# Attention scores on the four quadrants of TensorE, with keys kept in two forms

## Chip, cores, metric

One Trainium2 chip (trn2), 8 cores, one program on all of them. The metric is the device time of the slowest core in microseconds (us). The median of 3 runs of the kernel before is 768.72 us (767.96 to 770.18).

## The reference, cut to what matters

One decoder layer on 512 tokens of 2048 features, in float32, in three steps: token mixing, cross attention to 256 memory tokens, SwiGLU. The change lies in the mixing. A combined projection gives queries, keys and values of 32 heads of 64 features in three groups, each with its own rule of which keys a query sees:

```python
def hybrid_mixer(a, w_in, sinks, gain_a, gain_b, gain_c, w_out):
    proj = a @ w_in
    qa, ka, va, qb, kb, vb, qc, kc, vc = jnp.split(proj, offsets, axis=-1)
    ...
    oa = sliding_window_sink_attn(...)   # 8 heads, 2 key heads, window 128
    ob = _merge(moba_attn(...))          # 8 heads, causal here (2 blocks of 256)
    oc = _merge(dilated_mixture_attn(...))  # 16 heads, three dilations
    y = jnp.concatenate([rmsnorm(oa, gain_a), rmsnorm(ob, gain_b), rmsnorm(oc, gain_c)], axis=-1)
    return y @ w_out
```

In each, scores are q.k / 8 plus a bias by distance, then a softmax over the keys, then the probabilities times the values.

## The kernel before, in words

Each core owns 64 of the 512 tokens (`OWN`) and computes keys and values of all tokens that they may see. Weights come as a stream of units of 128x2048 float32 (1 MB) in a fixed order, `PLAN` (line 76), into a ring of 24 slots of SBUF; SyncE's queue issues each unit's DMA (lines 418 and 420) as soon as TensorE has freed its slot (`w_used`). Units of kind "k", "v", "mk" and "mv" are split into a high and a low part in float32r by ScalarE (line 488, or 469 by quarters) and VectorE (line 686, or 682), and multiplied as three float32r products (`product`, lines 928 to 930). Units of kind "q", "out", "gate", "up", "down" are multiplied as float32 with 64 columns of own tokens as weights (lines 1057, 1063, 1076), each pair of products going to the two halves of PSUM's partitions.

The 32 heads of the mixing are worked as 16 attentions of two heads each, numbered n = 0 to 15: n 0 to 3 (A) see 256 keys, 4 to 7 (B) 512, 8 to 15 (C) 384 (`mixer_keys`, line 43). A unit ("k", n) gives the keys of attention n, features of head 0 on partitions 0 to 63, of head 1 on 64 to 127, in bank 4 or in banks 0 and 1 in turn (A has one key unit for all four).

`HOST` (line 106) says beside which unit an attention runs; attention n stands in the unit of the next attention's keys. Every engine walks `PLAN` in the same order, and each unit has four parts t = 0 to 3. On TensorE, `after` does for a hosted attention: behind part 0 `scores(n)` (line 941), behind part 2 `turn(n)` (transposes of the probabilities, line 934), behind part 3 `mix(n)` (line 955, for n below 12). VectorE in such a unit does, in this order: `scale_queries(c)` if the unit follows the last of four "q" units (`TURN_Q`, line 112), `softmax(n)` (line 718), the low part of the next split unit (line 686), `output(n)` (line 742), `keys` of the unit (line 744, which waits for the unit's last product). ScalarE does the exponentials (line 531) and copies the turned probabilities from bank 7 to `pT` (line 541).

The scores of one attention are one float32 product with 128 weight columns: `q_diag` (two buffers of 128x128) holds the 64 queries of head 0 in its upper left quadrant and those of head 1 in its lower right, with zeros beside them. So both heads' scores, on all 128 partitions, come from one product over the 128 features, half of whose weights are zeros. GpSimd writes the two quadrants for every attention (line 452), once `scored` of the attention two before is set. In bank 6 the scores wait for softmax(n), which sets `neg_ready` when it has read them:

```python
def scores(n):
    s, w = n % 2, mixer_keys(n)
    pe.wait_ge(q_diag_done, n + 1)
    pe.wait_ge(k_done, k_index(n) + 1)
    if n:
        pe.wait_ge(neg_ready, n)
    mm(ps[:, 6, :w], q_diag[:, s, :], k_buf[k_index(n) % 2][:, :w], start=True, stop=True).then_inc(scored, 1)
```

`keys(n)` is one VectorE operation from PSUM to `k_buf` (line 750), times the norm of each key. At unit ("k", 12) VectorE has other work between `output` and `keys`: two reciprocals and a spread of a norm (lines 695 and 700).

Of the kernel before, what the change touches and what calls it, by code (L numbers as in the profile page):

```python
# [14 lines left out]
ALU = mybir.AluOpType  # L15
AX_X = mybir.AxisListType.X

P = 128
# [10 lines left out]
WIDE = 512  # L29
# [12 lines left out]

def mixer_keys(n):
    return 256 if n < FIRST_B else 512 if n < FIRST_C else 384


def head_slot(n):

    return n + 4 if n < FIRST_B else n - 4 if n < FIRST_C else n
# [167 lines left out]
def build(nc, x_own, x_keys, rows, mem, stream, gains, final_gain, sinks, bias_table, identity, pairs, out):  # L217
    with ExitStack() as ctx:
        def sb(name, shape, dt=F32):
            return ctx.enter_context(nc.sbuf_tensor(name, shape, dt))  # L220

        def sem(name):
            return ctx.enter_context(nc.semaphore(name))
# [12 lines left out]
        pT = sb("pT", [P, WIDE])  # L236
        bias = sb("bias", [P, 2, SEQ])
        k_odd = sb("k_odd", [P, SEQ])
        q_diag = sb("q_diag", [P, 2, P])
        chunk = sb("chunk", [P, HALF])  # L240
        rstd_key = sb("rstd_key", [P, SEQ])
        rstd_tok = sb("rstd_tok", [P, 2 * OWN])
# [55 lines left out]

        rstd_mem_row = v_a[:, :, :].rearrange("p a n -> p (a n)")
        km = bias[:, :, :].rearrange("p a (h n) -> p (a h) n", n=MEM_LEN)  # L300
        xqT = q_diag[:, :, :].rearrange("p a (h n) -> p (a h) n", n=OWN)
        xo_in = tiles(chunk[:, :])
        silu, g_tok = probs, pT
        gT = [bias[:, s, :] for s in range(2)]
# [18 lines left out]
        def half_of(half):  # L323
            return slice(half * OWN, (half + 1) * OWN)
# [8 lines left out]
        def value_bank(group, b):  # L333
            return ps[:, 7, tile_of(b)] if group == V_A else ps[:, V_BANKS[group][b], :]

        def pT_of(n):
            return pT_c1[:, n - FIRST_C1, :] if n >= FIRST_C1 else pT[:, :mixer_keys(n)]

# [3 lines left out]
        def per_token(ap, count):  # L342
            return ap.unsqueeze(1).broadcast_to([P, count, OWN])
# [17 lines left out]
        va_copied, va_turned, c0_scaled = sem("va_copied"), sem("va_turned"), sem("c0_scaled")  # L361
        v_by_act, v_by_dve = sem("v_by_act"), sem("v_by_dve")
        q_copied, q_turned, q_ready = sem("q_copied"), sem("q_turned"), sem("q_ready")
        k_done, q_diag_done = sem("k_done"), sem("q_diag_done")
        scored, neg_ready, exp_done, probs_ready = sem("scored"), sem("neg_ready"), sem("exp_done"), sem("probs_ready")
        turned, pT_done, mixed, out_copied = sem("turned"), sem("pT_done"), sem("mixed"), sem("out_copied")
        scaled_done = sem("scaled_done")
# [59 lines left out]
        @block.gpsimd  # L427
        def _(pool):
            nc.gpsimd.memset(eps, EPS)
            nc.gpsimd.memset(q_diag[:, :, :], 0.0)  # L430
            nc.gpsimd.memset(ones[:, :], 1.0).then_inc(consts_set, 1)
            pool.wait_ge(consts_set, 1)
            for i in range(4):
                pool.wait_ge(a_lo_done, 4 * i + 4)
                nc.gpsimd.tensor_tensor(own[:, 4 * i:4 * i + 4, :], hi_quarter[i][:, :, :OWN].bitcast(F32),
                                        lo_quarter[i][:, :, :OWN].bitcast(F32), ALU.add).then_inc(own_ready, 1)

            pool.wait_ge(norm_ready, N_KEY)
            pool.wait_ge(v_by_act, V_BY_ACT[V_C0])
            pool.wait_ge(v_by_dve, V_BY_DVE[V_C0])  # L440
            for b in range(len(V_BANKS[V_C0])):
                last = nc.gpsimd.tensor_scalar(values_c0[:, b, :], values_c0[:, b, :], rstd_col[:, b:b + 1], None, ALU.mult)
            last.then_inc(c0_scaled, 1)
            pool.wait_ge(c0_scaled, 1)
            for n in range(ATTENTIONS):
                s, p = n % 2, head_slot(n)
                pool.wait_ge(q_ready, n // 4 + 1)
                if n >= 2:
                    pool.wait_ge(scored, n - 1)
                for head in range(2):  # L450
                    at = half_of(head)
                    last = nc.gpsimd.tensor_copy(q_diag[at, s, at], heads[at, p, :])
                last.then_inc(q_diag_done, 1)

        @block.scalar
        def _(act):
# [206 lines left out]
        def _(dve):  # L663
            steps = [0]

            def settle(last):
                steps[0] += 1
                last.then_inc(dve_step, 1)
                dve.wait_ge(dve_step, steps[0])
# [42 lines left out]
            def scale_queries(c):  # L712
                dve.wait_ge(q_turned, c + 1)
                at = Q_SLOT[c]
                nc.vector.scalar_tensor_tensor(heads[:, at:at + 4, :], tiles(ps[:, 5, HALF:]), MIX_SCALE,
                                               per_token(rstd_key[:, :OWN], 4), ALU.mult, ALU.mult).then_inc(q_ready, 1)

            def softmax(n):
                s, w = n % 2, mixer_keys(n)
                with_sink = n < FIRST_B  # L720
                dve.wait_ge(bias_landed[s], 16 * (n // 2 + 1))
                dve.wait_ge(scored, n + 1)
                if n:
                    dve.wait_ge(turned, n)
                first = sink[:, n:n + 1] if with_sink else LOWEST
                settle(nc.vector.tensor_tensor_reduce(probs[:, :w], ps[:, 6, :w], bias[:, s, :w], 1.0, first, ALU.add,
                                                      ALU.max, row_max[s][:, 0:1]))
                last = nc.vector.tensor_scalar(neg_max[s][:, 0:1], row_max[s][:, 0:1], -1.0, None, ALU.mult)  # L728
                if with_sink:
                    settle(last)  # L730
                    last = nc.vector.tensor_scalar(sink_arg[s], neg_max[s][:, 0:1], first, None, ALU.add)
                last.then_inc(neg_ready, 1)
                dve.wait_ge(exp_done, n + 1)
                if with_sink:
                    settle(nc.vector.tensor_tensor(row_sum[s][:, 0:1], row_sum[s][:, 0:1], sink_exp[s], ALU.add))
                settle(nc.vector.reciprocal(row_inv[s][:, 0:1], row_sum[s][:, 0:1]))
                nc.vector.tensor_scalar(probs[:, :w], probs[:, :w], row_inv[s][:, 0:1], None, ALU.mult)\
                    .then_inc(probs_ready, 1)
# [5 lines left out]
            def keys(n):  # L744
                w, i = mixer_keys(n), k_index(n)
                dve.wait_ge(w_used, AT["k", n] + 1)
                if i > 1:

                    dve.wait_ge(scored, FIRST_B if i == 2 else n - 1)
                nc.vector.tensor_tensor(k_buf[i % 2][:, :w], ps[:, k_bank(n), :w], rstd_key[:, :w], ALU.mult)\  # L750
                    .then_inc(k_done, 1)

            def gained(first, count):

# [169 lines left out]
        def _(pe):  # L924
# [14 lines left out]
                pe.wait_ge(v_by_dve, V_BY_DVE[group])  # L939

            def scores(n):
                s, w = n % 2, mixer_keys(n)
                pe.wait_ge(q_diag_done, n + 1)
                pe.wait_ge(k_done, k_index(n) + 1)
                if n:
                    pe.wait_ge(neg_ready, n)
                mm(ps[:, 6, :w], q_diag[:, s, :], k_buf[k_index(n) % 2][:, :w], start=True, stop=True).then_inc(scored, 1)  # L947

            def turn(n):
                pe.wait_ge(probs_ready, n + 1)  # L950
# [4 lines left out]
            def mix(n):  # L955
                pe.wait_ge(pT_done, n + 1)
                values_ready((V_A, V_B, V_C0, V_C1)[n // 4])
                if FIRST_C <= n < FIRST_C1:
                    pe.wait_ge(c0_scaled, 1)
                if n and n <= FIRST_C1:  # L960
                    pe.wait_ge(out_copied, n)
                at = max(n - FIRST_C1, 0) * OWN
                v, p, blocks = values(n), pT_of(n), mixer_keys(n) // P
                for b in range(blocks):
                    for head in range(2):
                        half = half_of(head)
                        last = mm(ps[half, 4, at:at + OWN], v[:, b, half], p[:, b * P + head * OWN:b * P + (head + 1) * OWN],  # L967
                                  start=b == 0, stop=b == blocks - 1)
                last.then_inc(mixed, 1)

# [266 lines left out]
def bias_tables(np, core):  # L1237
    own, order = token_order(np, core)
    dist = own[:, None] - order[None, :]
    causal = dist >= 0  # L1240
    count_a = causal & (dist < 128)
    count_c = (causal & (dist <= 128)).astype(int) + (causal & (dist % 4 == 0)) + (causal & (dist % 16 == 0))

    def table(slope, count):
        value = np.log(np.maximum(count, 1).astype(np.float64)) - np.float64(slope) * dist
        return np.where(count > 0, value, NEG).astype(np.float32)

    def slopes(n):
        return (2.0 ** (-8.0 * np.arange(1, n + 1) / n)).astype(np.float32)

    a, b, c = slopes(8), slopes(8), slopes(16)
    two_of = [((a[n], a[n + 4]), count_a) for n in range(4)]
    two_of += [((b[2 * n], b[2 * n + 1]), causal) for n in range(4)]
    two_of += [((c[2 * n], c[2 * n + 1]), count_c) for n in range(8)]
    return np.concatenate([np.concatenate([table(s, count)[:, :mixer_keys(n)] for s in two])
                           for n, (two, count) in enumerate(two_of)], axis=1)


# [107 lines left out]
```

## Time and profile before

| | us |
|---|---|
| median of 3 runs | 768.72 |
| the profiled execution | 769.25 |
| its span (core 5, the slowest) | 767.5 |
| spans of the 8 cores | 756.8 to 767.5 |
| TensorE busy | 653.6 (85%) |
| VectorE busy | 175.5 (23%) |
| ScalarE busy | 155.3 (20%) |
| GpSimd busy | 18.4 (2%) |

The granted clock of TensorE is 0.989 to 0.997 of full speed on all cores. In the rows, PE is a product on TensorE, PEld its weight load, DVE VectorE, ACT ScalarE, POOL GpSimd, SP SyncE; L947 is line 947 of the kernel before. A float32 product stands in the trace as two records, a float32r one as one. The chain is the work that ended last, followed back from the last instruction; its pieces are start, duration, what, and do not overlap, so their durations add up to time. In the timeline the durations of TensorE include its pipeline and overlap; there the starts tell.

### The profile page before, as it was taken

To read this page: it belongs to the slowest core of one execution; us is meant where nothing else is said; L and a number is where in the kernel's file an instruction comes from. 1 tells how busy PE (TensorE), PEld (TensorE's weight loads), DVE (VectorE), ACT (ScalarE), POOL (GpSimd) and SP (SyncE) were. 2 spreads that over 40 slices of the span, in tenths; PEclk is the share of its full clock that TensorE was granted. 3 is DMA by queue.
4 is the path that set the end of the run, shared out by engine and by line. 5 is a ranking of instruction groups with operands and counts; after the bars stand their busy time and mean duration, and the time that the engine had idled before them with its cause. 6 is when DMAs were issued, how large, how long until landed. Compare 5 with 4: busy or idle time off the path is not lost.

```text
span 767.5 us, 8109 instructions; the slowest of 8 cores (756.8 to 767.5 us)
## 1 busy us (share of the span) xinstructions
PE 653.6 (85%) x3462; PEld 389.9 (51%) x3462; DVE 175.5 (23%) x287; ACT 155.3 (20%) x235; POOL 18.4 (2%) x46
## 2 busy tenths in 40 slices
PE   7799999999999999999999999667666665766666
PEld 6587877777998776886953333111111111212311
DVE  2576322332445332464421000000000000000001
ACT  3672332231324111454432000000000000000001
POOL 0001200000000000000000000000000000000000
PEclk9999999999999999999999999999999999999999
DMA  7999987335448699999999999999999999999995
GB/s 159 298 332 327 333 313 242 129 124 219 163 172 332 229 315 306 323 333 317 338 345 345 338 330 340 346 336 351 327 342 343 341 336 342 345 340 338 336 345 209
DMA packets 37476, 229.82 MB, mean 299 GB/s; under 512 B 4416, under 2 KB 6208, under 8 KB 11712
## 3 DMA queue, kind: packets, MB, share of 16 engines
q1 hardware_dynamic: 34416, 222.18, 85.2%
q10 hardware_dynamic: 3024, 7.12, 3.1%
q8 instruction: 27, 0.44, 0.2%
q14 instruction: 9, 0.07, 0.0%
HBM read 228.76 MB, written 0.52 MB: 299 GB/s over the span
## 4 chain that ended last, share of the span: by engine, by line
PE 55%; DMA 41%; SPq 2%; ACT 1%; DVE 0%; issue 0%; ACTq 0%
DMA slot_raw<-stream 41%; PE ps L928 12%; PE ps L930 11%; PE ps L929 11%; PE ps L1057 6%; PE ps L1076 5%; PE ps L1063 5%; PE ps L947 1%; PE ps L934 1%; SPq L390 1%; SPq L418 1%; PE ps L967 1%; PE ps L1000 0%; PE ps L1192 0%; PE ps L974 0%
## 5 line engine op out<-in xcount | busy, mean ns | idle before, releaser
L1076 PE MATMUL ps<-slot_raw,own 128*64 128x512 f32 x640 | 152.2, 613 | 51.0 <-DMA slot_raw<-stream 50.8
L928 PE MATMUL ps<-slot 128*128 128x512 f32 (+2 forms) x480 | 180.4, 376 | 8.4 <-DVE slot L682 8.3
L930 PE MATMUL ps<-slot 128*128 128x512 f32 (+2 forms) x480 | 170.7, 356 | 0.0
L929 PE MATMUL ps<-slot 128*128 128x512 f32 (+2 forms) x480 | 170.5, 355 | 0.0
L1076 PEld LDWEIGHTS ps<-slot_raw,own 128*64 128x64 f32 x640 | 42.8, 140 | 158.8 <-DMA slot_raw<-stream 84.2
L1057 PE MATMUL ps<-slot_raw,bias 128*64 128x512 f32 x352 | 85.0, 607 | 36.3 <-DMA slot_raw<-stream 36.3
L928 PEld LDWEIGHTS ps<-slot 128*128 128x128 f32 x480 | 90.9, 189 | 27.9 <-DVE slot L682 10.3
L929 PEld LDWEIGHTS ps<-slot 128*128 128x128 f32 x480 | 91.0, 190 | 11.3 <-issue 1.0
L930 PEld LDWEIGHTS ps<-slot 128*128 128x128 f32 x480 | 90.8, 189 | 10.6
L912 DVE SCALAR_TENSOR_TENSOR pT<-ps,small,probs 128x512 f32<-128x512 f32 (+1 forms) x6 | 4.2, 707 | 312.8 <-PE ps L1076 263.8
L1057 PEld LDWEIGHTS ps<-slot_raw,bias 128*64 128x64 f32 x352 | 22.9, 136 | 93.9 <-DMA slot_raw<-stream 57.2
L1063 PE MATMUL ps<-slot_raw,own 128*64 128x256 f32 x448 | 51.3, 381 | 9.2 <-DMA slot_raw<-stream 9.2
L682 DVE TENSOR_TENSOR slot<-slot_raw,slot 128x512 fp32r<-128x512 f32 x60 | 41.2, 694 | 43.6 <-ACT slot L469 43.6
L469 ACT ACTIVATE slot<-slot_raw 128x512 fp32r<-128x512 f32 x60 | 37.6, 630 | 47.6 <-PE ps L930 38.7
L686 DVE TENSOR_TENSOR slot<-slot_raw,slot 128x2048 fp32r<-128x2048 f32 x19 | 43.6, 2294 | 8.1 <-ACT slot L488 8.1
L1063 PEld LDWEIGHTS ps<-slot_raw,own 128*64 128x64 f32 x448 | 31.3, 137 | 27.2 <-DMA slot_raw<-stream 10.0
L488 ACT ACTIVATE slot<-slot_raw 128x2048 fp32r<-128x2048 f32 x19 | 36.4, 1915 | 42.6 <-PE ps L930 33.8
L643 ACT ACTIVATE probs<-ps,small 128x512 f32<-128x512 f32 (+1 forms) x6 | 3.9, 654 | 185.0 <-PE ps L1076 152.0
L650 ACT ACTIVATE bias<-ps 128x512 f32<-128x512 f32 (+1 forms) x6 | 3.4, 562 | 126.7 <-PE ps L934 126.7
L1057 PE MATMUL ps<-slot_raw,own 128*64 128x512 f32 x128 | 28.3, 595 | 0.0
L531 ACT ACTIVATE probs<-probs,small 128x384 f32<-128x384 f32 (+2 forms) x16 | 9.8, 615 | 49.9 <-DVE small L728 49.9
L1057 PEld LDWEIGHTS ps<-slot_raw,own 128*64 128x64 f32 x128 | 8.8, 137 | 17.1 <-issue 17.1
(132 smaller groups left out, 287.8 us busy)
## 6 DMA issues: line engine op xcount, KB each, us to landing
slot_raw<-stream SPq DMA_DIRECT2D x199, 1024.0 KB, 29.7
slot_raw<-stream SPq DMA_DIRECT2D x16, 256.0 KB, 12.4
slot_raw<-x_keys SPq DMA_DIRECT2D x7, 512.0 KB, 14.8
slot_raw<-stream SPq DMA_DIRECT2D x6, 512.0 KB, 16.5
slot_raw<-rows ACTq DMA_DIRECT2D x2, 1024.0 KB, 12.4
bias<-bias_table ACTq DMA_DIRECT2D x8, 192.0 KB, 4.5
bias<-bias_table ACTq DMA_DIRECT2D x4, 256.0 KB, 3.6
slot_raw<-mem SPq DMA_DIRECT2D x2, 512.0 KB, 11.0
```

Source lines behind the costliest of these rows:

```text
L390: sp.dma_start(x_quarter[first // 4][:, at, :], x_keys[first // 4][:, at, :]).then_inc(x_landed[i], 16)
L469: nc.scalar.activation(hi_part(u)[:, quarter(t)], ring(u)[:, quarter(t)], ACT.Copy).then_inc(quarter_hi, 1)
L488: nc.scalar.activation(hi_part(u), ring(u), ACT.Copy).then_inc(w_hi_done, 1)
L531: nc.scalar.activation(probs[:, :w], probs[:, :w], ACT.Exp, bias=neg_max[s][:, 0:1], accum_out=row_sum[s][:, 0:1]).then_inc(exp_done, 1)
L682: nc.vector.tensor_tensor(ring_lo(u)[:, quarter(t)], ring(u)[:, quarter(t)], hi_part(u)[:, quarter(t)].bitcast(F32), ALU.subtract).then_in ...
L686: nc.vector.tensor_tensor(ring_lo(u), ring(u), hi_part(u).bitcast(F32), ALU.subtract).then_inc(w_lo_done, 1)
L928: mm(dst, l_hi, r_hi, start=start, stop=False)
L929: mm(dst, l_hi, r_lo, start=False, stop=False)
L930: return mm(dst, l_lo, r_hi, start=False, stop=stop)
L1057: return mm(ps[half_of(t % 2), 2 + t // 2, :], stationary, ring(v)[:, quarter(t)], start=start, stop=stop)
L1063: last = mm(ps[half_of(half), bank, :HALF], own[:, k, :], ring(v)[:, at:at + HALF], start=k == 0, stop=k == KT - 1)
L1076: return mm(ps[half_of(t % 2), bank, :], own[:, k, :], ring(v)[:, quarter(t)], start=k == 0, stop=k == KT - 1)
```

## The change

- The scores of an attention are four float32 products of 64 features by 64 queries, one for each quadrant: the rows (features on partitions 0 to 63 or 64 to 127) times the columns (output partitions 0 to 63 for head 0, 64 to 127 for head 1). The keys of an attention fall into a near and a far part (`mixer_parts`: 128 and 128, 256 and 256, 256 and 128). Products that read rows 0 to 63 do the near number of keys and write the end of bank 6; those that read rows 64 to 127 do the far number and write the start of bank 7, so that the scores lie in one piece over the border of the banks.
- For that, `keys(n)` writes the keys in two forms with four operations: each head's features on its own partitions for its first part, and on the other head's partitions for the rest. VectorE moves them across partitions on the way out of PSUM.
- `q_swapped` holds the queries of four attentions with the heads' partitions swapped. VectorE writes it with two copies at the end of `scale_queries`, for c > 0 behind a wait for the four scores before. `q_diag`, its memset and GpSimd's copies are gone.
- `scores(n)` waits for `pT_done` of the attention before as well, since half of bank 7 is used; score 0 waits for the A values, which stood in bank 7.
- The order of a head's blocks of keys changes for head 1 (`block_of`): in the bias table, and in the values that `mix` takes.

```diff
+def mixer_parts(n):
+    near = (mixer_keys(n) // P + 1) // 2 * P
+    return near, mixer_keys(n) - near
+
+def block_of(n, head, b):
+    blocks, far = mixer_keys(n) // P, mixer_parts(n)[1] // P
+    return (b + head * far) % blocks
...
-        q_diag = sb("q_diag", [P, 2, P])
+        q_swapped = sb("q_swapped", [P, 4, OWN])
...
+        def scores_of(n):
+            near, far = mixer_parts(n)
+            return ps[:, 6:8, :].rearrange("p a n -> p (a n)")[:, WIDE - near:WIDE + far]
...
-            nc.gpsimd.memset(q_diag[:, :, :], 0.0)
...
-            pool.wait_ge(c0_scaled, 1)
-            for n in range(ATTENTIONS):
-                s, p = n % 2, head_slot(n)
-                pool.wait_ge(q_ready, n // 4 + 1)
-                if n >= 2:
-                    pool.wait_ge(scored, n - 1)
-                for head in range(2):
-                    at = half_of(head)
-                    last = nc.gpsimd.tensor_copy(q_diag[at, s, at], heads[at, p, :])
-                last.then_inc(q_diag_done, 1)
...
+                dve.wait_ge(q_ready, c + 1)
+                if c:
+                    dve.wait_ge(scored, 4 * c)
+                for head in range(2):
+                    last = nc.vector.tensor_copy(q_swapped[half_of(1 - head), :, :], heads[half_of(head), at:at + 4, :])
+                last.then_inc(q_swap_done, 1)
...
-                settle(nc.vector.tensor_tensor_reduce(probs[:, :w], ps[:, 6, :w], bias[:, s, :w], 1.0, first, ALU.add,
+                settle(nc.vector.tensor_tensor_reduce(probs[:, :w], scores_of(n), bias[:, s, :w], 1.0, first, ALU.add,
...
-                nc.vector.tensor_tensor(k_buf[i % 2][:, :w], ps[:, k_bank(n), :w], rstd_key[:, :w], ALU.mult)\
-                    .then_inc(k_done, 1)
+                near, far = mixer_parts(n)
+                def keep(to, dst, head, first, count):
+                    return nc.vector.tensor_tensor(k_buf[i % 2][half_of(to), dst:dst + count],
+                                                   ps[half_of(head), k_bank(n), first:first + count],
+                                                   rstd_key[half_of(head), first:first + count], ALU.mult)
+                keep(0, 0, 0, 0, near)
+                keep(1, 0, 1, 0, far)
+                keep(0, near, 1, far, near)
+                keep(1, near, 0, near, far).then_inc(k_done, 1)
...
             def scores(n):
-                s, w = n % 2, mixer_keys(n)
-                pe.wait_ge(q_diag_done, n + 1)
+                pe.wait_ge(q_swap_done, n // 4 + 1)
                 pe.wait_ge(k_done, k_index(n) + 1)
                 if n:
                     pe.wait_ge(neg_ready, n)
-                mm(ps[:, 6, :w], q_diag[:, s, :], k_buf[k_index(n) % 2][:, :w], start=True, stop=True).then_inc(scored, 1)
+                    pe.wait_ge(pT_done, n)
+                else:
+                    values_ready(V_A)
+                p, k_in = head_slot(n), k_buf[k_index(n) % 2]
+                queries = heads[:, p, :], q_swapped[:, n % 4, :]
+                for other in range(2):
+                    for rows in range(2):
+                        head, count = rows ^ other, mixer_parts(n)[rows]
+                        last = mm(ps[half_of(head), 6 + rows, WIDE - count if rows == 0 else 0:WIDE if rows == 0 else count],
+                                  queries[other][half_of(rows), :],
+                                  k_in[half_of(rows), other * mixer_parts(n)[0]:other * mixer_parts(n)[0] + count],
+                                  start=True, stop=True)
+                last.then_inc(scored, 1)
...
-                        last = mm(ps[half, 4, at:at + OWN], v[:, b, half], p[:, b * P + head * OWN:b * P + (head + 1) * OWN],
+                        last = mm(ps[half, 4, at:at + OWN], v[:, block_of(n, head, b), half], p[:, b * P + head * OWN:b * P + (head + 1) * OWN],
...
+    def in_blocks(t, n, head):
+        return np.concatenate([t[:, block_of(n, head, b) * P:(block_of(n, head, b) + 1) * P]
+                               for b in range(mixer_keys(n) // P)], axis=1)
```

## Rows read from the trace of the kernel before

**Rows 1.** The page: the span in 40 slices of 19.2 us, busy tenths.
```profile
PE   7799999999999999999999999667666665766666
...
DMA  7999987335448699999999999999999999999995
```

**Rows 2.** Stretches of core 5: from:to, length, busy of each engine, clock, DMA share, GB/s.
```profile
250.00:255.00 5.00, 5.00 (x31) 4.91 (x30) 2.79 (x3) 0.81 (x3) 0.00 (x0) 1.00 0.17 41
...
305.00:310.00 5.00, 5.00 (x24) 4.14 (x23) 0.75 (x2) 1.27 (x2) 0.00 (x0) 1.00 0.84 229
...
320.00:330.00 10.00, 10.00 (x48) 8.37 (x47) 5.34 (x10) 4.53 (x10) 0.00 (x0) 1.00 0.98 340
```

**Rows 3.** The chain that ended last: start us, us, what; L947 are the scores.
```profile
87.68 0.43 PE ps L947 x2
...
143.69 0.86 PE ps L947 x2
...
153.25 0.61 PE ps L967 x16
...
199.99 0.65 PE ps L947 x2
207.23 0.50 PE ps L967 x12
...
227.78 6.91 PE ps L1063 x64
...
247.62 0.88 PE ps L947 x2
...
297.94 0.65 PE ps L947 x2
```

**Rows 4.** Timeline around a score of 384 keys: start us, us, engine, line.
```profile
209.68 0.33 PE L930 MATMUL ps<-slot 128*128 128x384 f32 x1
209.68 0.36 PEld L947 LDWEIGHTS ps<-slot_raw,q_diag 128*128 128x128 f32 x2
...
210.67 0.34 PE L929 MATMUL ps<-slot 128*128 128x384 f32 x1
```

**Rows 5.** Timeline around the cross attention's scores, products of 64 columns (L986).
```profile
385.24 0.39 PE L930 MATMUL ps<-slot 128*128 128x512 f32 x1
385.55 0.63 PEld L986 LDWEIGHTS ps<-bias,q_diag 128*64 128x64 f32 x8 [0.35 <-issue]
...
386.91 0.40 PE L929 MATMUL ps<-slot 128*128 128x512 f32 x1
```

**Rows 6.** Timeline of TensorE around the mixing of attention 8, L967.
```profile
206.89 0.34 PE L930 MATMUL ps<-slot 128*128 128x384 f32 x1
...
207.94 0.34 PE L929 MATMUL ps<-slot 128*128 128x384 f32 x1
```

**Rows 7.** Groups of VectorE by line and shape: busy us, mean ns.
```profile
L737 DVE TENSOR_SCALAR probs<-probs,small 128x256 f32<-128x256 f32 x4 | 1.4, 354 | 0.1
...
L700 DVE TENSOR_SCALAR chunk<-ident,small 128x128 f32<-128x128 f32 x2 | 0.5, 285 | 0.0
...
L750 DVE TENSOR_TENSOR slot_raw<-ps,rstd_key 128x256 f32<-128x256 f32 x1 | 0.4, 409 | 0.0
```

**Rows 8.** Timeline of VectorE at the keys of attentions 4 and 9.
```profile
140.93 0.68 DVE L750 TENSOR_TENSOR k_odd<-ps,rstd_key 128x512 f32<-128x512 f32 x1
...
207.78 0.23 DVE L742 COPY tokens<-ps 128x64 f32<-128x64 f32 x1 [2.66 <-PE ps L967]
207.92 0.55 DVE L750 TENSOR_TENSOR slot_raw<-ps,rstd_key 128x384 f32<-128x384 f32 x1
```

**Rows 9.** Timeline of VectorE ahead of score 12.
```profile
246.56 0.48 DVE L700 TENSOR_SCALAR chunk<-ident,small 128x128 f32<-128x128 f32 x2
246.96 0.55 DVE L750 TENSOR_TENSOR k_odd<-ps,rstd_key 128x384 f32<-128x384 f32 x1
```

**Rows 10.** Timeline: the end of softmax 7 on VectorE and its turn on TensorE.
```profile
192.48 0.49 DVE L737 TENSOR_SCALAR probs<-probs,small 128x512 f32<-128x512 f32 x1
...
194.38 0.60 PE L934 MATMUL ps<-ident,probs 128*128 128x128 f32 x4
```

More of the change, by code:

```diff
@@ L300, in build @@
         km = bias[:, :, :].rearrange("p a (h n) -> p (a h) n", n=MEM_LEN)
-        xqT = q_diag[:, :, :].rearrange("p a (h n) -> p (a h) n", n=OWN)
+        xqT = q_swapped[:, :, :]
         xo_in = tiles(chunk[:, :])
@@ L363, in build @@
         q_copied, q_turned, q_ready = sem("q_copied"), sem("q_turned"), sem("q_ready")
-        k_done, q_diag_done = sem("k_done"), sem("q_diag_done")
+        k_done, q_swap_done = sem("k_done"), sem("q_swap_done")
         scored, neg_ready, exp_done, probs_ready = sem("scored"), sem("neg_ready"), sem("exp_done"), sem("probs_ready")
@@ L1254, in bias_tables @@
     two_of += [((c[2 * n], c[2 * n + 1]), count_c) for n in range(8)]
-    return np.concatenate([np.concatenate([table(s, count)[:, :mixer_keys(n)] for s in two])
+    def in_blocks(t, n, head):
+        return np.concatenate([t[:, block_of(n, head, b) * P:(block_of(n, head, b) + 1) * P]
+                               for b in range(mixer_keys(n) // P)], axis=1)
+    return np.concatenate([np.concatenate([in_blocks(table(s, count), n, head) for head, s in enumerate(two)])
                            for n, (two, count) in enumerate(two_of)], axis=1)
```

## The prediction

> **What bounds the kernel now.** I read the page of the slowest core first, then the stretches, then single lines. In its 40 slices the row of TensorE stands at 9 from slice 3 to 25 and at 5 to 7 behind it; the DMA row dips to 3 to 5 in slices 8 to 12 and is full from slice 15 on [rows 1]. So there are two stages: first TensorE sets the pace and the weight ring waits for its slots, later the DMA engines do. Where the first ends decides whether a saving is kept. By stretches the DMA share is 0.17 at 250 to 255 us, still 0.84 at 305 to 310, and 0.98 at 320 to 330 [rows 2]. What TensorE does before some 315 us therefore moves the release of ring slots, and behind it a fixed amount of stream is left at a fixed rate. All sixteen scores start between 87 and 298 us [rows 3], so whatever they cost or save reaches the end one for one. The chain of waits agrees: line 947 stands on it at every score. The profiled execution took 769.25 us (span 767.5), 0.5 over the median of 768.72.
>
> **A score today.** One float32 product is two records. On the chain it takes 0.43 us for 256 keys, 0.86 for 512 and 0.65 for 384, which is its streaming time, for it stands in the same 128x128 form as the products around it: its weights load while the product ahead still streams (LDWEIGHTS at 209.68, when the last product starts), and there is no gap [rows 3, 4]. Check: from line 930 at 209.68 to line 929 at 210.67 is 0.99; two ordinary pitches of 0.173 taken off leave 0.645 [rows 4].
>
> **What four quadrant products cost.** The trace has no 64x64 product. The nearest are products of 64 columns, which use half of the array's columns. They run two side by side: 64 records of 256 columns take 6.91 us on the chain, 0.216 a pair, which is what one record streams alone (a score of 256 keys is two records in 0.43) [rows 3]. A score's four products are eight records. If all four quadrants run side by side, a score is two rounds as long as its wider part: 2 x 0.216 = 0.43 us for 512 and 384 keys (near part 256), 2 x 0.108 = 0.22 for 256 keys (near part 128, half of 0.216).
> To that comes the change of form. The eight records of the cross attention's scores show it [rows 5]: the product ahead starts at 385.24 and the second product behind at 386.91, 1.67 us; less two pitches of 0.23 (the products around are 512 wide there) that is 1.21, where four rounds of 0.216 make 0.86: 0.35 us more. The mixing says the same: with 12 records it spans 206.89 to 207.94, 1.05 [rows 6]; less 2 x 0.173 is 0.70; 16 records take 0.61 us on the chain and 12 take 0.50, so a pair is 0.055 and six are 0.33 [rows 3]: 0.37 are left. One part can be seen: the weight load had waited 0.35 us ("issue") instead of running ahead [rows 5]. Today a score pays none of it.
> So by size:
> - 256 keys (4 scores): 0.35 + 0.22 = 0.57 against 0.43, +0.14 each, +0.56.
> - 512 keys (4): 0.35 + 0.43 = 0.78 against 0.86, -0.08 each, -0.32.
> - 384 keys (8): 0.78 against 0.65, +0.13 each; seven of them +0.91. The eighth comes below.
> Bounds of the unknown: with no price for the change of form the same three lines are -0.21, -0.43 and -0.22; with that price and the four products strictly one after another (eight records in a row) they are +0.8, +1.2 and +1.0. I take the middle because both rows of 64-column work agree on 0.35 and on products side by side.
> The page "TensorE: Matmul & The Clock Gate" of the Trainium skill (Part 3, packing small matmuls) puts the span of tiles that differ in row and column groups at one matmul plus about 4 ns for each further tile; by that the four stand side by side, as I take it, and the rows here show it for two.
>
> **The keys on VectorE.** keys(n) is one operation of 0.41, 0.55 or 0.68 us for 256, 384, 512 keys [rows 7, 8]; it becomes four on 64 partitions. Partitions run side by side, so a piece costs its columns: 256 columns 0.41; 128 columns 0.28 (the nearest 128-wide operation, line 700, takes 0.285) [rows 7]. 384 keys: 2 x 0.41 + 2 x 0.28 = 1.38, and with a gap of some 0.03 us each about 1.5, +0.94; 512 keys 1.76, +1.08; 256 keys 1.2, once. From below, if each piece starts 0.09 early as line 750 does behind line 742 (207.92 against 207.78 + 0.23) [rows 8], 384 keys take 1.1, +0.55. I take the upper end: the pieces hop between the halves of the partitions, which no operation of this trace does, and so the overlap of line 750 is no evidence for them; with the lower end the sum falls by 0.4. By the Trainium skill, "VectorE: DVE Perf Modes" (two Vector instructions with no wait between them), an operation whose start quadrant differs from the last one's is held until that one has finished; by it the pieces do not overlap. No run shows it yet.
> What hides it: for a 384-key block keys start at 207.92 and would end at 209.4; the score's weight load stands at 209.68 [rows 4, 8]. About 0.2 us are left, and if that cover goes, each of scores 8 to 10 adds what is over. For 512 keys 140.93 + 1.76 = 142.7, and the chain has that score at 143.69 [rows 3, 8]: over 0.5 left. One place has no cover: score 12. There reciprocals and the spread of a norm stand ahead of keys(12); they end at 246.96 + 0.55 = 247.51 [rows 9], and the chain has the score at 247.62 with 0.88 us where its like take 0.65 [rows 3]: TensorE already waits for them. All of +0.94 shows there, plus 0.04 (the entry drain falls into the wait): +0.98.
>
> **The swapped queries.** Four times two copies of 64 partitions x 256 join VectorE, at most 0.354 us each by line 737's 256 columns [rows 7]: 0.75 with gaps. They stand ahead of softmax(3), (7) and (11). Their new wait (scored, 4c) is the score that the softmax behind them waits for anyway; queued behind it are the softmax, the split of the next unit's low part and the output copy. At softmax 7 the probabilities were ready at 192.48 + 0.49 = 192.97 and will be at 193.7, and the turn on TensorE starts at 194.38 [rows 10]. The split behind it moves as far and is used a whole unit later; softmax 3 has a longer unit ahead of its turn, softmax 11 the same. Hidden, 0; if that cover goes, only what is over 1.4 us shows.
>
> **The rest.** GpSimd loses its 32 small copies, which lie between two scores and which no score on the chain waits for; 0. Scores now wait for pT_done(n), since bank 7 holds half of them: mix(n-1) has waited for it already up to n = 12, and behind that four units of the output projection lie between the copy and the score; 0. Score 0 also waits for v_a, which is copied in the unit before; 0. Softmax reads the same number of columns, across two banks; value blocks and bias table only change order; DMAs are the same in number and size: 0.
>
> **Sum.** +0.56 - 0.32 + 0.91 + 0.98 = +2.1 us. On the profiled execution that is 771.4, on the median 768.72 + 2.1 = 770.9, slower by 0.28%. A measurement of this kernel can tell about 0.3% (2.3 us) from no change, so the forecast stands at the edge of that bound.
>
> **Rivals.**
> 1. **The quadrants join without a gap**: the 0.35 us belongs to the 64-column form, not to leaving the 128x128 one. Then -0.21 x 4 - 0.43 x 4 - 0.22 x 7 = -4.1, and score 12 at +0.94 - 0.22 = +0.7: -3.4, 765.3. The point of decision is 0.35 us against the saving of 0.2 to 0.4: the total turns faster when a change of form costs less than about 0.2. Against it speak both [rows 5, 6]; for it, that no row shows this form. The Trainium skill's "TensorEngine Tiling (Array Packing)" (Tiling Modes, key properties) says that changing the mode drains the engine, which would decide against this rival. Chance 0.15.
> 2. **Only two run side by side**: two rounds of two, four half-rounds a score. 256 keys: 4 x 0.108 + 0.35 = 0.78, +0.35; 512 keys: 1.21, +0.35; 384 keys: 1.21, +0.56. Sum 1.4 + 1.4 + 4.5 + 0.9 = +8.2, 776.9. For it: rows show pairs, never four. Chance 0.14.
> 3. **The halves of the rows take turns altogether**: 4 x 0.8 + 4 x 1.2 + 8 x 1.0 + 0.9 = +16.9, 785.6. This is also the case in which the change does not do what it says. Chance 0.06.
>
> **How the numbers follow.** The forecast's case has 0.65; its own range is 769 to 773.5: the lower end with keys that overlap and entries that are half hidden by the wait, the upper with 0.3 us more at scores 8 to 10 and 0.05 more at each first round, for twice as many weight loads. It splits at 771.0 about evenly, 0.33 within 0.3% and 0.32 over it. Rivals 2 and 3 give 0.20 slower, rival 1 0.15 faster. Faster 0.15, same 0.33, slower 0.52. The range reaches to rival 1 and to rival 2 and leaves out rival 3 and the tails: 765.0 to 777.5.
>
> **What would show it.** On TensorE, the line of the scores should have 128 records of 64x64; at a 384-key score the product ahead to the second product behind should be 0.35 + 0.78 = 1.13 us (0.99 before; this 0.35 is two ordinary pitches), with the weight load waiting about 0.3 us ahead of it. If it is 0.78, rival 1 holds; 1.55, rival 2. All four first records should start within 0.05 us of each other. VectorE should show four key operations of 0.28 and 0.41 us, about 1.5 us in all, and TensorE idle 1.2 us ahead of score 12 and nowhere else on the path. The prediction is wrong in its frame if the last dip of the DMA share lies well before 300 us, so that late scores cost nothing, or if a score of block 8 to 10 waits for its keys by more than 0.3 us.

## The result and the profile after

Over 20 runs of each, the changed kernel takes 769.16 us (median) and the kernel before 766.44. The ratio is 1.0033, with a 95% interval of 1.0019 to 1.0047: slower by 1.5 to 3.6 us. The forecast was +2.1 us, 0.28%. Its time of 770.9 us stood on the first three runs of the kernel before, whose median (768.72) lies 2.3 us above that of all 20; that is why the measured 769.16 lies 1.7 below it though the change has the size forecast. The profiled execution of the changed kernel took 772.13 us, its span is 770.3 on core 6. Some executions run with one die at a lower clock; the ratios leave them out (each of the two medians above includes one), and so late_from_5 and late_from_5_again in experiment 5 have one time each.

The page of the changed kernel, its span in 40 slices, looks as before [rows 1]: TensorE full up to slice 25, the DMA engines full from slice 15 on.

```profile
PE   8899999999999999999999999666666656766666
...
DMA  8999978428658799999999999999999999999994
```

The scores are now line 979. Their timeline at a score of 384 keys, to be held against [rows 4] (start, duration, engine, line):

```profile
205.85 0.34 PE L953 MATMUL ps<-slot 128*128 128x384 f32 x1
206.12 0.43 PE L979 MATMUL ps<-slot_raw,tokens 64*64 64x256 f32 x2
206.14 0.43 PE L979 MATMUL ps<-slot_raw,q_swapped 64*64 64x256 f32 x2
206.29 0.27 PE L979 MATMUL ps<-slot_raw,tokens 64*64 64x128 f32 x1
206.30 0.27 PE L979 MATMUL ps<-slot_raw,q_swapped 64*64 64x128 f32 x1
206.39 0.38 PE L979 MATMUL ps<-slot_raw,tokens 64*64 64x256 f32 x1
206.40 0.38 PE L979 MATMUL ps<-slot_raw,q_swapped 64*64 64x256 f32 x1
206.71 0.44 PE L951 MATMUL ps<-slot 128*128 128x384 f32 x1
206.99 0.34 PE L952 MATMUL ps<-slot 128*128 128x384 f32 x1
```

The first four records, one for each quadrant, start within 0.02 us. The second records start 0.17 us later for the far part and 0.27 for the near. So all four run side by side, in two rounds. From the product ahead (205.85) to the second one behind (206.99) it is 1.14 us, where the kernel before has 0.99. The load queue shows what is between: it waits ahead of the block and again behind it.

```profile
206.12 0.14 PEld L979 LDWEIGHTS ps<-slot_raw,tokens 64*64 64x64 f32 x2 [0.25 <-issue]
...
206.71 0.19 PEld L951 LDWEIGHTS ps<-slot 128*128 128x128 f32 x1 [0.38 <-issue]
```

The chain that ended last, to be held against [rows 3]: a score of 256 keys is 0.38 (0.43 before), one of 512 keys 0.59 (0.86) and one of 384 keys 0.59 (0.65). Read alone, it would say that every score became shorter. But what a change of form costs (the drain) is booked on the products behind: behind the 384-key score the chain has 0.37 us for a product whose pitch is 0.17. And ahead of score 12 stands an idle stretch of 1.03 us.

```profile
95.79 0.38 PE ps L979 x8
...
140.01 0.59 PE ps L979 x8
...
206.19 0.59 PE ps L979 x6
206.78 0.37 PE ps L951
...
244.15 1.03 issue
245.18 0.66 PE ps L979 x6
```

VectorE's timeline says what that stretch waits for, keys(12), which start at the end of the norm's work and take 1.45 us, where one operation took 0.55 [rows 9]:

```profile
243.23 0.48 DVE L706 TENSOR_SCALAR chunk<-ident,small 128x128 f32<-128x128 f32 x2
243.63 1.45 DVE L767 TENSOR_TENSOR k_odd<-ps,rstd_key 64x256 f32<-64x256 f32 x4
```

**A sharper ruler than the total.** The start of score 0 lies anywhere from 76.7 to 87.5 us on the eight cores of one execution, and the spans differ by 10 us. The stretch from the start of score 0 to the start of score 15 does not: in the timelines it is 210.26 us on all eight cores of the kernel before and 212.42 to 212.45 on all eight of the changed one, +2.2. Here are its ends, the scores' own rows, of the kernel before and of the changed one:

```profile
87.52 0.59 PE L947 MATMUL ps<-slot_raw,q_diag 128*128 128x256 f32 x2
...
297.78 0.81 PE L947 MATMUL ps<-slot_raw,q_diag 128*128 128x384 f32 x2
```

```profile
83.36 0.33 PE L979 MATMUL ps<-slot_raw,tokens 64*64 64x128 f32 x2
...
295.80 0.43 PE L979 MATMUL ps<-slot_raw,tokens 64*64 64x256 f32 x2
```

What lies outside it comes to another 0.14 us: 0.09 by which score 0 starts later behind the product ahead of it, and 0.05 at the end of score 15. I call this the stretch below. It takes part of the kernel alone, so each time it is used it stands beside the ratio of the whole. Between the two stands the mean span, the mean of the eight cores' spans over the executions that a ratio uses: it takes in the whole kernel, and scatters less than the slowest core's time. Where it is given, the figure behind "give or take" is two standard errors.

### The profile page after: what moved, and what is told of

Read it like the earlier page. It is cut to its first block, busy times and chain, and to the rows that moved or that the text cites. A ratio compares the mean times of both kernels' runs of the same rounds, so it can differ in the third digit from the quotient of the medians.

```text
span 770.3 us, 8319 instructions; the slowest of 8 cores (760.4 to 770.3 us)
## 1 busy us (share of the span) xinstructions
PE 652.6 (85%) x3558; PEld 385.1 (50%) x3558; DVE 189.8 (25%) x334; ACT 155.0 (20%) x235; POOL 11.6 (2%) x13
## 4 chain that ended last, share of the span: by engine, by line
PE 52%; DMA 42%; SPq 3%; ACT 1%; DVE 1%; issue 0%; ACTq 0%; DVEq 0%
DMA slot_raw<-stream 42%; PE ps L951 11%; PE ps L953 10%; PE ps L952 10%; PE ps L1093 6%; PE ps L1112 6%; PE ps L1099 4%; SPq L435 2%; PE ps L957 1%; PE ps L979 1%; PE ps L1003 1%; SPq L416 1%; SPq L407 1%; DVE slot L692 1%; ACT slot L494 0%
```

## The experiments

Ratios are to the kernel before, run on the same chip.

**1. The wait at score 12 (keys12_first).** VectorE does keys(12) ahead of the norm's work:

```diff
+                if kind == "k" and step[1]:
+                    keys(step[1])
                 if step == ("k", FIRST_C1):
                     invert(N_AB, rstd_tok[:, :])
                     invert(N_MEM, rstd_mem)
                     spread(chunk, rstd_mem, MB)
-                if kind == "k" and step[1]:
-                    keys(step[1])
```

> The changed kernel with one move: VectorE does keys(12) ahead of the two reciprocals and the spread. Theory (the sum of the prediction): score 12 no longer waits, product ahead to second product behind falls from 2.23 to 1.13 us as at its like, so -1.1 us against the changed kernel and +1.0 against the kernel before, ratio about 1.0013. Rival (the wait at score 12 is hidden by the DMA stage, the loss is all in the change of form): no change against the changed kernel, +2.1 to +2.7 against the kernel before, ratio about 1.003.

Measured: ratio 1.0028 (1.0006 to 1.0050), stretch 211.34 us on the eight cores. The stretch falls by the 1.1 us expected (1.10), and score 12 is now like its like: 245.18 to 246.32, 1.14 us.

```profile
245.18 0.34 PE L953 MATMUL ps<-slot 128*128 128x384 f32 x1
...
246.32 0.34 PE L952 MATMUL ps<-slot 128*128 128x384 f32 x1
```

The ratio can't tell 1.0013 from 1.003, and by itself it lies at the rival's value; this run shows the 1.1 us on TensorE and not in the total (mean span +1.7 us on the kernel before, give or take 0.6, between the two). The two kernels of experiment 3 differ by the same move and ran on the same chip: with it the stretch is 0.75 us shorter and the mean span 1.2 us (763.0 to 761.8, give or take 0.5). So time saved at score 12 does reach the end, and the rival falls.

**2. Is the change of form the price? (forms_in_turn, forms_apart).** Each score is computed three times over, with three full products of 128 columns beside it, once in turn and once sorted.

```diff
+                for _ in range(3):
+                    mm(ps[:, 6, :P], ident[:, :], k_in[:, :P], start=True, stop=True)
...
                     for other in range(2):
                         for rows in range(2):
...
```

In forms_in_turn the four quadrant products stand inside this loop, in forms_apart in a second loop of three behind it.

> The changed kernel, each score three times over, each time with one float32 product of 128x128 by 128 columns ahead of it: full, quadrants, full, quadrants, full, quadrants. The output is the same. Nothing in between waits for a semaphore. Theory (0.35 us is the price of leaving and entering the 128x128 form): against the same work sorted by form, 2 more changes at each of 16 scores, 32 x 0.35 = +11.2 us. Rival (the 0.35 belongs to the semaphore waits at the block's ends or to the first fill, not to the form): within 2 us of the sorted one.

> The same work as the kernel with the forms in turn, sorted: three full products, then three times the quadrants. Streaming time alone: three full products of 0.215 and two more rounds of 0.22 (256 keys) or 0.43 us: 4 x 1.08 + 12 x 1.50 = +22.3 us on the changed kernel, less about 1 hidden in the wait at score 12, so about +24 us on the kernel before, ratio 1.031. With the forms in turn about +35, ratio 1.045.

Measured: ratio 1.0464 (1.0434 to 1.0494) in turn and 1.0324 (1.0279 to 1.0370) sorted, a difference of 1.4% or 10.7 us where 11.2 were expected. The stretch is 244.2 us (on seven of the eight cores; on the eighth the granted clock fell to 0.5 of full speed for a moment between scores 12 and 13, and it is 245.7) against 233.55, 10.65 for 30 more changes: 0.355 us each. The chain at one score of 384 keys, in turn (first fence) and sorted (second; L981 and L982 are the scores, L976 the full product):

```profile
216.27 0.22 PE ps L976 x2
216.49 0.59 PE ps L981 x6
217.08 0.42 PE ps L976 x2
217.50 0.59 PE ps L981 x6
218.08 0.42 PE ps L976 x2
218.50 0.59 PE ps L981 x6
```

```profile
208.03 0.67 PE ps L976 x6
208.69 1.45 PE ps L982 x18
```

The first takes 2.82 us from its start to its end, the second 2.12: 0.70 for two more changes. A full product takes 0.22 behind its own kind and 0.42 behind quadrants; a score 0.59 behind a full product and 1.45 / 3 = 0.48 in a row. No semaphore stands between them, so the rival that put the 0.35 on the waits at the block's ends falls. The sorted kernel lies at +24.8 us on the kernel before, expected +24.

**3. Two narrow blocks side by side (mix_beside, mix_beside_k12).** mix(n-1) moves to right before scores(n), and its output copy ahead of softmax(n):

```diff
                     if t == 0:
+                        if 1 <= n <= FIRST_C1:
+                            mix(n - 1)
                         scores(n)
...
-                    if t == 3 and n < FIRST_C1:
-                        mix(n)
...
                 if v in HOST:
+                    if 1 <= HOST[v] <= FIRST_C1:
+                        output(HOST[v] - 1)
                     softmax(HOST[v])
```

> The changed kernel with mix(n-1) moved from the end of its unit to right before scores(n), so that two blocks of narrow products stand side by side, and output(n-1) ahead of softmax(n). Theory (0.35 us is paid for leaving and entering the 128x128 form, not for the narrow products): 12 of 28 such changes fall away, -4.2 us against the changed kernel, about -2 us against the kernel before, ratio 0.997. Rival (going from 64 columns of all rows to 64x64 costs as much as going from 128x128): two blocks side by side save only the half of each, or nothing, 0 to -2 us against the changed kernel.

> Both moves together. Theory: -4.2 - 1.0 = about -5.2 us against the changed kernel, about -3 against the kernel before, ratio 0.996: the first version that would beat both. Rival (the change of form between the narrow kinds costs as much): about -1 against the changed kernel, ratio 1.001.

Measured: mix_beside 1.0006 (0.9986 to 1.0026), stretch 210.64 to 210.67; with the move of keys(12) 0.9981 (0.9963 to 0.9999), stretch 209.89. Against the changed kernel that is -1.8 us in the stretch, not -4.2, and -2.55 with both moves, where I had expected -5.2 and the rival -1: my expectation missed twice. The timeline of mix_beside shows one reason:

```profile
205.51 0.34 PE L953 MATMUL ps<-slot 128*128 128x384 f32 x1
205.78 0.57 PE L1003 MATMUL ps<-pT,slot_raw 128*64 128x64 f32 x12
206.28 0.43 PE L979 MATMUL ps<-slot_raw,tokens 64*64 64x256 f32 x2
...
207.14 0.33 PE L952 MATMUL ps<-slot 128*128 128x384 f32 x1
```

Both blocks together take 1.63 us (205.51 to 207.14). Apart, in the changed kernel, they are 1.14 for the score and 1.05 for the mixing (203.07 to 204.12 in its timeline), less the two pitches counted twice, 1.84. So 0.21 are saved of 0.35, and 0.14 remain: the last of the twelve records (0.222 each) starts at 205.78 + 0.57 - 0.22 = 206.13 and streams for 0.055, to 206.18, and the next block starts at 206.28. The 64x64 form is left or entered at a price from the 128x64 one too, a smaller one. The rival of this experiment was nearer than my theory.

The other reason is in the count. Only nine of the twelve pairs save. The mixings of attentions 2, 6 and 10 stood ahead of a unit of queries, whose products have 64 columns too, so they had no change of form behind them. The chain of the changed kernel has mixing 9 and mixing 10 (each 0.50), with a full product behind the one and the queries' products behind the other:

```profile
213.60 0.50 PE ps L1003 x12
214.10 0.38 PE ps L951
...
223.79 0.50 PE ps L1003 x12
224.29 6.91 PE ps L1099 x64
```

Score by score, by the time from the start of score 0, mix_beside_k12 gains 0.20 to 0.25 us on keys12_first at each of the nine and loses 0.16 to 0.17 at each of scores 3, 7 and 11, beside which these three mixings now stand. Together that is the -1.45 between the two stretches (211.34 and 209.89). The rest of the -1.80 of mix_beside lies at score 12, where the output copy no longer stands ahead of keys(12) on VectorE and TensorE waits less.

**4. The keys' pieces (key_pieces_halved).** Each of the four operations is cut in two on the same partitions, `keep(to, dst, head, first, count // 2)` and the same again for the rest.

> The changed kernel with each of the four key pieces cut in two on the same partitions, eight operations. Every second piece then keeps its partitions. If pieces overlap where the partitions stay and not where they change, the second halves start some 0.1 us before the first ones end, and 384 keys take about 4 x 0.155 (the fixed part) less 4 x 0.1, +0.2 to +0.3 us; if nothing overlaps, +0.6 to +0.7. The cover at scores 8 to 10 is 0.3 us in the changed kernel: with +0.2 to +0.3 they wait under 0.1, with +0.6 or more about 0.3 to 0.4 each. Score 12 waits the whole of it on top in either case.

Measured: 771.49 us in its one run; the stretch 212.71, +0.27. The timeline, first of the changed kernel, then of this one:

```profile
204.09 1.45 DVE L767 TENSOR_TENSOR slot_raw<-ps,rstd_key 64x256 f32<-64x256 f32 x4
```

```profile
208.35 1.73 DVE L767 TENSOR_TENSOR slot_raw<-ps,rstd_key 64x128 f32<-64x128 f32 x8
```

Four pieces have means of 0.419 and 0.289 us, which sum to 1.42 and take 1.45: nothing overlaps among them. Eight have 0.283 and 0.217, sum 2.00, and take 1.73: the four that keep their partitions start 0.07 to 0.08 us before the one ahead ends, and the three that change them start 0.01 behind it. Against the changed kernel TensorE is later nowhere except at score 12, by 0.29. So scores 8 to 10 still had cover for 0.28 us more, and the prediction's "about 0.2" was too small.

**5. Where a microsecond of TensorE counts (late_from_5, late_from_15, late_from_gate3, late_from_5_again).** Idle-work products of the full form, with an output that nothing reads, ahead of a score or in the FFN:

```diff
+                if n == 5:
+                    for _ in range(12):
+                        mm(ps[:, 6, :512], ident[:, :], k_in[:, :512], start=True, stop=True)
```

The second has `n == 15`, 16 products and 384 columns; the third 12 products of `h[:, 0, :]` into bank 7 behind part 0 of unit ("gate", 3, 2).

> The changed kernel with 12 idle-work products (0.86 us each, 10.3 us) ahead of score 5, at about 153 us. Theory (up to some 315 us TensorE sets the pace): the end moves one for one, +10.3 on the changed kernel, +12.5 on the kernel before, ratio 1.016. Rival (the DMA stage has slack enough to take some of it): clearly less than 10.

> The same 10.3 us (16 products of 0.65) ahead of score 15, at about 296 us. Theory (the last dip of the DMA share lies behind that place, so late scores count in full): again about +10, ratio 1.016. Rival (the last dip that matters is the deep one at 250 to 255 us, and scores 13 to 15 cost nothing): well below 10, down to 0 to 3 on the changed kernel, since the weights that have landed by then cover it.

> The changed kernel with 12 idle-work products of 512 columns (10.3 us) on TensorE in the third gate block of the FFN, where the DMA share is 1.00 and TensorE waits for weights between units. Theory (there the DMA engines set the end): nothing of it is seen, ratio to the kernel before as that of the changed kernel, 1.003. Rival (time on TensorE reaches the end wherever it is spent): +10.3 more, ratio 1.016.

> The same kernel as late_from_5, which had only one undisturbed run (779.4 us, about +10 on the changed kernel). Theory: +10.3 on the changed kernel, ratio to the kernel before 1.016. Rival: below 1.010.

Measured: late_from_15 has ratio 1.0152 (1.0119 to 1.0186), 1.2% or 9.1 us over the changed kernel's ratio. late_from_5 and late_from_5_again have one usable time each, 779.38 and 778.04 us, beside a kernel before at 766.6 and about 766.5: +12.8 and +11.5, and +2.5 of it is the change itself. late_from_gate3 has ratio 1.0013 (0.9994 to 1.0033): none of its 10.3 us is seen. The mean span says the same more sharply, against the kernel before on the same chip: +12.3 and +12.5 in the two executions at score 5, +11.7 at score 15 (give or take 1.2), and +2.45 in late_from_gate3 (give or take 0.5), which is what the change alone costs. The page of late_from_5 shows the same stage structure, with a deeper dip:

```profile
DMA  8999969325759699999999999999999999999993
```

So both early places count nearly in full and the late one not at all. For score 5 that rests on two executions, for score 15 on four.

**6. What is the gain of the best version worth? (before_keys12, mix_beside_k12_again).** The same move of keys(12) as in experiment 1, made in the kernel before.

> The kernel before with only the move of keys(12) ahead of the reciprocals and the spread. Theory (the products in quadrants earn nothing even where two narrow blocks share a change of form): the stretch from score 0 to score 15 falls from 210.26 us by the 0.37 that score 12 waits, to 209.89, the same as that of the changed kernel with both moves; ratio 0.9995, no change that can be told. Rival (the version with both moves is faster because of the quadrants): this one stays at 210.2 or above.

> The changed kernel with both moves again, beside the kernel before with one move on the same chip. Theory: a stretch of 209.89 us in both, and times that agree within their intervals, both 0 to 0.2% under the kernel before. Rival: this one at 0.998 or below and clearly faster than the kernel before with one move.

Measured: before_keys12 1.0010 (0.9985 to 1.0035), stretch 209.89 on all eight cores; mix_beside_k12_again 0.9980 (0.9959 to 1.0001), stretch 209.89 on all eight. The stretches are equal to 0.01 us, as expected. The totals overlap, but both runs of the version with quadrants lie at 0.998, which is nearer to the rival. The mean spans are 759.8 us with the quadrants and 760.5 in before_keys12, 0.6 apart, give or take 1.0, and the kernel before has 760.3. So a gain of some tenths of a microsecond outside the stretch stays open, and none is shown.

## Why the prediction held, and which terms were off

| step | predicted | measured |
|---|---|---|
| score of 256 keys, on TensorE | +0.14 | 0.895 to 1.032: +0.14 |
| 512 keys | -0.08 | 1.321 to 1.246: -0.08 |
| 384 keys | +0.13 | 0.99 to 1.133: +0.14 |
| a change of form | 0.35 | 0.355 (experiment 2) |
| four quadrants at once | yes, with a chance of 0.80 | first records within 0.02 us |
| keys of 384 | 1.5, no overlap | 1.45, no overlap |
| idle ahead of score 12 | 1.2 | 1.03 |
| score 12 | +0.98 | 1.364 to 2.232: +0.87 |
| query copies | 0.75, hidden | 0.59, hidden |
| all of it | +2.1 | +2.2 stretch, +2.5 (1.5 to 3.6) total |

The score figures run from the start of the product ahead to that of the second one behind, read from the timelines of both kernels.

- **The sum.** 4 x 0.14 - 4 x 0.08 + 6 x 0.14 + 0.87 is 1.95 for scores 0 to 14, and the stretch shows 2.18. The missing 0.2 is a part that the prediction did not price: from one 384-key score to the next TensorE falls behind by 0.17 us (scores 8 to 11) or 0.19 (13 and 14), of which the score is 0.14. The other 0.03 lies right behind the block: counted from the start of a score, the second product behind it starts 0.045 us later than in the kernel before, the fourth 0.06 and the sixth 0.07. So the price of the change of form reaches past the second product behind, at which the table stops. Where another 0.02 at scores 13 and 14 comes from stays open.
- **Score 12** is the term that was mis-sized, by 0.11 of 0.98. The keys grew by 0.90 where 0.94 was reckoned. And the block itself, from its start to the second product behind, takes 0.87 us where it took 0.90 before, because the drain ahead of it falls into the wait: -0.03 where the prediction put +0.04. That this miss and the unpriced 0.2 have opposite signs, so that the sum comes out nearer than its terms, is luck.
- **Rival 1** (no gap) is refuted by experiment 2, **rivals 2 and 3** by the timeline of the first records. TensorE's clock does not enter: the granted clock is 0.989 to 1.000 of full speed on all cores before and after.
- **The swapped queries** are hidden. The timeline of the changed kernel at softmax 7 has the copies at 186.34 and the probabilities done at 189.42, 1.0 us ahead of the turn at 190.41; in [rows 10] it was 1.4 us ahead. So 0.4 of the 1.4 us of cover is used:

```profile
186.34 0.59 DVE L728 COPY q_swapped<-tokens 64x256 f32<-64x256 f32 x2 [0.27 <-PE ps L979]
...
188.93 0.49 DVE L750 TENSOR_SCALAR probs<-probs,small 128x512 f32<-128x512 f32 x1
...
190.41 0.60 PE L957 MATMUL ps<-ident,probs 128*128 128x128 f32 x4
```

- **The frame**, that TensorE sets the pace as far as the last score, is confirmed by experiment 5, 9.1 of 10.3 us at score 15 (about 296 us); up to 315 us no run tested it. The evidence named for it was poor, though. I read the end of the first stage from the last dip of the DMA share on core 5, and said that a last dip well before 300 us would prove the frame wrong. On core 0 of the changed kernel the share is 0.96 to 1.05 in the stretches at 250, 290 and 305 us, and by the sign named the frame would have been wrong on this core; yet late_from_15 has a mean span 9.3 us longer than the change alone accounts for. A full share doesn't say that TensorE has slack. What TensorE waits for does. These are its waits in the changed kernel, from 240 to 330 us and then from 450 to 600 (what waits, for what: us in all, times, longest):

```profile
PE ps L979 <- issue: 1.0, 1, 1.0
```

```profile
PE ps L1112 <- DMA slot_raw<-stream: 35.1, 30, 1.9
PE ps L1093 <- DMA slot_raw<-stream: 9.6, 8, 1.6
```

In the first stretch it waits at score 12 alone and for no weights, on any of the eight cores; in the second it waits 44.7 us for weights, and there the 10.3 us of late_from_gate3 vanish. The DMA issues differ in the same way, in the median from issue to landing (the last figure), again for the two stretches:

```profile
slot_raw<-stream SPq DMA_DIRECT2D x26, 1024.0 KB, 10.8
```

```profile
slot_raw<-stream SPq DMA_DIRECT2D x49, 1024.0 KB, 33.9
```

At the rates of these stretches, 292 and 340 GB/s, a unit of 1 MB takes 3.6 and 3.1 us, so an issued load has some three units' time ahead of it in the first and eleven in the second. I read this so that with three a late release soon empties the queue and with eleven it doesn't; no run tests that.
- **The bound of 0.3%.** The forecast was put at its edge and the measured ratio is too, so which of "same" and "slower" came out was luck: the measured ratio lies 0.0003 over the bound.

## What to carry to other kernels

Cutting a product into quadrants saves streaming time only: on a block of 0.43 to 0.86 us it saved 0.2 to 0.4, and the change to the narrow form and back took 0.355 us, which a product in the form of its neighbours does not pay. So compare a block's saving with that price before the rewrite, and put narrow blocks next to each other where they do not stand beside one already (0.21 saved per pair here, and up to 0.17 lost at each of the three that did). Look also at the one place where the engine that feeds the block has no cover: here the longer wait took 0.73 us of 2.2 (moving keys(12) gives back 1.10 in the changed kernel and 0.37 in the kernel before). And measure a small change on a stretch that repeats to 0.03 us, beside the total that scatters by several.

## What the runs showed of the hardware

- Products of all four quadrants, float32, start within 0.02 us of each other and stream at the same time (the 384-key score of the changed kernel). I had put a fifth of the chance on less.
- Entering the quadrants from the 64-column form costs too, about 0.14 us of the 0.355 (experiment 3). By the Trainium skill, "TensorEngine Tiling (Array Packing)" (Tiling Modes, key properties), a change of tiling mode drains the engine; the runs here agree, and add that the drains differ.
- Two VectorE operations in a row overlap by 0.07 to 0.08 us when they keep their halves of the partitions and lie 0.01 apart when they change them (experiment 4). "VectorE: DVE Perf Modes" of the Trainium skill (two Vector instructions with no wait between them) says that an operation of the second kind is held; the trace agrees.
- A copy of 64 partitions x 256 within SBUF took 0.29 us in seven of the eight cases; the first, of the queries of attentions 0 to 3, took 0.65, and no run says why. At softmax 7 two of them took 0.59, 0.01 apart.
